# Decoder layer on eight cores: FFN2's residual rows from transposes, a smaller and later LayerNorm row load, and a weight ring of 20 slots

## The chip, the cores and the metric

One Trainium2 chip, 8 cores, one launch. Every core runs the same program on its own 64 prompt tokens (with the 128 tokens before them) and its own 4 sample tokens. The metric is the device time of the slowest core in microseconds.

## The reference, cut to what matters

All in float32, model width 1024, FFN width 2816:

```
def ffn_half_step(x, w1, w3, w2, g, b):
    return layer_norm(ALPHA * x + 0.5 * swiglu(x, w1, w3, w2), g, b)
...
hp = ffn_half_step(xp, ffn1_w1[l], ffn1_w3[l], ffn1_w2[l], ln1_g[l], ln1_b[l])
mp, pu, pk, pv = mixer_prompt(hp, w_in[l], pool_w_grp[l], ...)
hp = layer_norm(ALPHA * hp + mp, ln2_g[l], ln2_b[l])
xp = ffn_half_step(hp, ffn2_w1[l], ffn2_w3[l], ffn2_w2[l], ln3_g[l], ln3_b[l])
```

The mixer is one input projection, a pooling branch, a sliding-window attention branch, gates and an output projection. The same is done for the sample tokens. `h2`, the output of the second layer norm, is needed twice by FFN2: as the input of its matmuls and, multiplied by ALPHA, as the residual that is added before the third layer norm.

## The kernel before, in words

**Weights.** All weights are cut into 174 units of 128x1024 float32 (512 KB each), numbered in the order in which TensorE uses them: 66 for FFN1, then k, v, q, pool, gates, branch outputs, `w_out`, and 66 for FFN2 (44 for its two up projections, 22 for the down projection). SyncE loads unit after unit into the ring `raw`, which has `RING` = 16 slots. Before the load of unit u it waits until the unit 16 places earlier has been split by VectorE (`lo_done`), or used by TensorE if that unit is used as it is.

**Splitting.** Most units are multiplied as a high and a low part: ScalarE copies `raw` to `split_hi` (line 543), VectorE subtracts to get `split_lo` (line 753), and TensorE does two or three matmuls with them. There are 5 slots for split units, so ScalarE splits unit u + 5 when TensorE is done with unit u. K, v, q and one unit of FFN2 are used unsplit.

**Layout.** FFN1 works with channels on partitions and tokens in columns (196 columns, lines 1102 to 1105). From q on, most units are matmuls with 68 rows of tokens (64 prompt, 4 sample) and 512 output columns, three for each 128 channels (lines 1110, 1111, 1112), so six a unit. Where channels are needed on partitions again, TensorE transposes through `transposes` (line 1148) into a PSUM bank.

**PSUM banks.** The list `FILLS` names everything that fills a bank, in order, with the engine that empties it; fill n uses bank n mod 5 and `begin` makes TensorE wait until fill n - 5 has been emptied.

**FFN2.** The 2816 hidden channels are done in six chunks (`CHUNKS`), each a gate part `g2_c` (4 units) and an up part `u2_c` (4 units), then `hid_t` is made and turned (`ht{c}`). The down projection has two halves of 11 units. The output rows then go through layer norm 3 on VectorE.

**Residual rows.** After layer norm 2 the normalised rows `tok` (before gain and bias) are transposed, and gain and bias are applied per channel to give `h2`. The residual in rows is made apart from that: in FFN2, at the units `H2_ROWS_AT`, VectorE computes `tok2 = tok * g2` and `tok2 += b2` with gain and bias rows that stand in `ln_rows` for every token row (line 1003). `ln_rows` holds four rows (gain and bias of layer norms 2 and 3) broadcast to 68 partitions; GpSimd issues its load after FFN1's last hidden tile (line 475). The two rows of layer norm 3 are used at the very end (lines 1025 and 1033).

**Order.** Each engine's program is written out by hand, unit by unit: `after(u)` says what ScalarE or VectorE does beside the splits once TensorE is at unit u.

Of the kernel before, what the change touches and what calls it, by code (L numbers as in the profile page):

```python
# [72 lines left out]
PARTS = UNITS - len(WHOLE)  # L73
RING = 16
PIECES = (4, 2, 2)
# [8 lines left out]

LAST = len(CHUNKS) - 1

FILLS = [(f"{n}{f}", "V") for f in range(NF) for n in "gu"]
# [3 lines left out]
FILLS += [(n, "A" if n[:2] == "h1" else "V") for n in ("po0", "ao0", "h1t0", "h1t1", "po1", "mt0", "ao1", "wo0", "mt1", "wo1a", "wo1b", "h2t0", "h2t1")]  # L91
for _c in range(len(CHUNKS)):
    FILLS += [(f"g2_{_c}", "A")] + [(f"ht{_c - 1}", "V")] * (0 < _c < LAST) + [(f"u2_{_c}", "V")]
FILLS += [(n, "V") for n in ("down2_0", f"ht{LAST - 1}", f"ht{LAST}", "down2_1a", "down2_1b")]
# [25 lines left out]
ROOM = [[n for n in range(UNITS) if PUT_OFF.get(n, n) == u] for u in range(UNITS)]  # L120
H2_ROWS_AT = (U_D2 - 11, U_D2 - 7)
HT_AT = {1: LAST - 1, 4: LAST}

# [67 lines left out]
def program(nc, a, out):  # L191
    ctx = ExitStack()
    with ctx:
        def sb(name, shape, dt=F32, where=None):
            return (where or ctx).enter_context(nc.sbuf_tensor(name, shape, dt))
# [9 lines left out]
        vecs = sb("vecs", [P, sum(VEC_COLS.values())])  # L205
        ln_rows = sb("ln_rows", [N, 4, D])
        std = sb("std", [P, T])
# [43 lines left out]
        with ExitStack() as att_mem:  # L251
# [10 lines left out]
            wins = sb("wins", [P, NG, NG, LINE], F32, att_mem)  # L262
        hid2 = sb("hid2", [P, NF, 2, N], F32R)
        psum = ctx.enter_context(nc.psum_tensor("psum", [P, 8, 512], F32))

# [85 lines left out]
        h2_done = sem("h2_done")  # L351
        h2_row = sem("h2_row")
        h2_pair = sem("h2_pair")
# [104 lines left out]
        def _(pool):  # L458
# [7 lines left out]
            for f in range(NF):  # L466
                if f == SIDE_AT:
# [6 lines left out]
                    .then_inc(hid_done, 1)  # L474
            pool.dma_start(ln_rows[:, :, :].rearrange("p i d -> p (i d)"), a["ln_rows"].broadcast_to([N, 4 * D])) \
                .then_inc(rows_in, 16)
            pool.wait_ge(side_in, 16 * SIDE_DMAS)
# [49 lines left out]
            for c0, n, at in ((0, OWN, BUF), (OWN, DS, LINE - DS)):  # L527
                pool.tensor_tensor(z[:, :, c0:c0 + n], z[:, :, c0:c0 + n], line[:, :, at:at + n], ALU.subtract) \
                    .then_inc(z_done, 1)


        @block.scalar
        def _(s):
# [60 lines left out]
            def after(u):  # L594
# [78 lines left out]
                elif u < U_F2:  # L673
# [11 lines left out]
                    if u == U_F2 - 1:  # L685
# [8 lines left out]
                        s.activation(x2[:, 4:KD, 0, 0:N], h2[:, 4:KD, :], ACT.Copy).then_inc(h2_hi_done, 1)  # L694
                elif u < U_D2:
                    for c, (_, width) in enumerate(CHUNKS):
                        u0, n = first_unit(f"g2_{c}")
# [42 lines left out]
        def _(v):  # L740
# [136 lines left out]
            def after(u):  # L877
# [118 lines left out]
                elif u < U_D2:  # L996

                    for i, op in enumerate((ALU.mult, ALU.add)):
                        if u == H2_ROWS_AT[i]:
                            v.wait_ge(rows_in, 16)  # L1000
                            if i:
                                v.wait_ge(h2_row, 1)
                            v.tensor_tensor(tok2[:, :], (tok, tok2)[i][:, :], ln_rows[:, i, :], op).then_inc(h2_row, 1)
                    for c, (_, width) in enumerate(CHUNKS):
# [8 lines left out]
                else:  # L1013
# [3 lines left out]
                    if u == U_D2 + NF // 2 + 2:  # L1017
                        v.wait_ge(h2_row, 2)
                        row_stats(tok2, 0, HALF, "down2_0")
                    if u == UNITS - 1:  # L1020
                        last_stats(tok2, u, D2_LAST, 1)
                        v.wait_ge(bn_done, 2)
                        for n in range(2):
                            cols = slice(n * HALF, (n + 1) * HALF)
                            v.scalar_tensor_tensor(out=tok2[:, cols], in0=tok2[:, cols], scalar=bn_mv[:, 0:1],
                                                   in1=ln_rows[:, 2, cols], op0=ALU.subtract, op1=ALU.mult) \
                                .then_inc(scaled, 1)
                        v.wait_ge(row_std_done, 2)
                        step(v.reciprocal(row_std[:, :], row_std[:, :]))
                        for n in range(2):  # L1030
                            cols = slice(n * HALF, (n + 1) * HALF)
                            v.wait_ge(scaled, n + 1)
                            v.scalar_tensor_tensor(out=tok2[:, cols], in0=tok2[:, cols], scalar=row_std[:, 0:1],
                                                   in1=ln_rows[:, 3, cols], op0=ALU.mult, op1=ALU.add) \
                                .then_inc(y_done, 1)
# [47 lines left out]
        def _(pe):  # L1083
# [252 lines left out]

            for c, (_, width) in enumerate(CHUNKS):
                for name in (f"g2_{c}", f"u2_{c}"):
                    u0, n = first_unit(name)
# [88 lines left out]
def laid_out(inputs):  # L1428
# [7 lines left out]
    vecs = np.concatenate([ln, x["pool_scale"][0].reshape(NG, P).T, by_row], axis=1)  # L1436
    ln_rows = np.concatenate([x[f"ln{i}_{n}"][0] for i in (2, 3) for n in "gb"])[None]
    grp_w = np.ascontiguousarray(x["pool_w_grp"][0].transpose(1, 0, 2))
# [41 lines left out]
```

## Time and profile before

| what | value |
|---|---|
| time, median of 2 runs | 370.08 us (347.36 and 392.79) |
| the profiled execution | 347.96 us |
| its span, slowest core (core 1) | 346.0 us |
| spans of all cores | 343.4 to 346.0 us |
| TensorE busy in that span | 332.8 us, 96% |
| granted TensorE clock, core 1 | 0.993 |

The span runs from the first to the last instruction of the core; the execution's own time is 1.96 us longer. Engines overlap, so their busy times are not added. A profile counts an engine as busy while an instruction is in it; a wait shows as idle time, with what ended it.

### The profile page before, as it was taken

What the parts mean: (1) busy time and instruction counts of PE and PEld (TensorE: products, weight loads), DVE (VectorE), ACT (ScalarE), POOL (GpSimd) and SP (SyncE); (2) the same over time, 40 slices, a digit from 0 to 9 for tenths busy, and PEclk for the clock granted to TensorE, in tenths of its full rate; (3) what the DMA queues carried; (4) which work ended last, traced back from release to release, by engine and by line L of the source; (5) the groups of instructions that cost most, each with busy time, mean ns of one, the idle gap of its engine ahead of it and who ended that gap; (6) DMA issues with size and microseconds to landing.
All of it is one profiled execution on the core that took longest, in us unless ns stands there. A gap on an engine that the chain in (4) does not pass through costs nothing.

```text
span 346.0 us, 5407 instructions; the slowest of 8 cores (343.4 to 346.0 us)
## 1 busy us (share of the span) xinstructions
PE 332.8 (96%) x2002; PEld 277.4 (80%) x2002; DVE 276.8 (80%) x378; ACT 229.1 (66%) x342; POOL 41.5 (12%) x64
## 2 busy tenths in 40 slices
PE   6899999999999999999999999999999999999990
PEld 5799999999999999999946656678556665775990
DVE  2589777777777666678698998999999989998954
ACT  3697666676666654454357796985688887889720
POOL 0012111111151401054100910000000000000000
PEclk9999999999999999999999999999999999999997
DMA  6999999999789699866079999999499999999900
GB/s 156 311 339 339 313 313 358 336 342 286 226 254 314 230 226 331 287 166 215 12 226 300 325 347 347 333 300 330 150 283 334 346 340 344 306 326 346 326 14 32
DMA packets 28578, 95.23 MB, mean 275 GB/s; under 512 B 3772, under 2 KB 5724, under 8 KB 28484
## 3 DMA queue, kind: packets, MB, share of 16 engines
q1 hardware_dynamic: 28104, 92.65, 82.6%
q0 software_dynamic: 448, 2.23, 2.6%
q8 instruction: 16, 0.26, 0.3%
q14 instruction: 10, 0.08, 0.1%
HBM read 94.26 MB, written 0.61 MB: 274 GB/s over the span
## 4 chain that ended last, share of the span: by engine, by line
PE 87%; DVE 7%; DMA 2%; issue 1%; SPq 1%; ACT 0%; DVEq 0%; ACTq 0%
PE psum L1105 28%; PE psum L1104 13%; PE psum L1110 12%; PE psum L1111 12%; PE psum L1112 12%; DVE split_lo L753 4%; PE psum L1102 3%; PE psum L1123 3%; DMA act<-in_x 2%; PE psum L1215 2%; PE psum L1103 1%; PE psum L1169 1%; PE psum L1148 1%; SPq L428 1%; DVE rot_s L850 1%
## 5 line engine op out<-in xcount | busy, mean ns | idle before, releaser
L753 DVE TENSOR_TENSOR split_lo<-raw,split_hi 128x1024 fp32r<-128x1024 f32 x164 | 198.1, 1236 | 42.8 <-ACT split_hi L543 42.6
L543 ACT ACTIVATE split_hi<-raw 128x1024 fp32r<-128x1024 f32 x164 | 171.9, 1056 | 38.8 <-PE psum L1112 22.7
L1105 PE MATMUL psum<-x,split_hi 128*128 128x392 f32 x308 | 95.9, 371 | 0.0
L1104 PE MATMUL psum<-x,split_lo 128*128 128x196 f32 x308 | 80.9, 263 | 2.1 <-DVE x L1067 2.1
L1104 PEld LDWEIGHTS psum<-x,split_lo 128*128 128x128 f32 x308 | 60.4, 196 | 3.2 <-issue 3.2
L1105 PEld LDWEIGHTS psum<-x,split_hi 128*128 128x128 f32 x308 | 59.6, 194 | 0.0
L1110 PE MATMUL psum<-split_hi,x 128*68 128x512 f32 (+2 forms) x134 | 52.2, 389 | 0.0
L1111 PE MATMUL psum<-split_hi,x 128*68 128x512 f32 (+2 forms) x134 | 51.1, 381 | 0.0
L1112 PE MATMUL psum<-split_lo,x 128*68 128x512 f32 (+2 forms) x134 | 50.9, 380 | 0.0
L1105 PE MATMUL psum<-hid,split_hi 128*128 128x392 f32 x168 | 49.4, 362 | 0.0
L1104 PE MATMUL psum<-hid,split_lo 128*128 128x196 f32 x168 | 42.8, 255 | 0.0
L555 ACT ACTIVATE half<-psum 128x196 f32<-128x196 f32 x44 | 14.6, 331 | 29.5 <-PE psum L1105 29.5
L1104 PEld LDWEIGHTS psum<-hid,split_lo 128*128 128x128 f32 x168 | 32.1, 191 | 0.0
L1105 PEld LDWEIGHTS psum<-hid,split_hi 128*128 128x128 f32 x168 | 31.6, 188 | 0.0
L1110 PEld LDWEIGHTS psum<-split_hi,x 128*68 128x68 f32 (+1 forms) x134 | 18.6, 139 | 11.4 <-issue 0.9
L473 POOL TENSOR_TENSOR hid<-prod,hid 128x196 fp32r<-128x196 f32 x22 | 15.8, 716 | 99.6 <-ACT hid L587 99.6
L1112 PEld LDWEIGHTS psum<-split_lo,x 128*68 128x68 f32 (+1 forms) x134 | 18.6, 139 | 10.9
L1111 PEld LDWEIGHTS psum<-split_hi,x 128*68 128x68 f32 (+1 forms) x134 | 18.6, 139 | 10.3 <-issue 0.6
L1110 PE MATMUL psum<-split_hi,hid 128*68 128x256 f32 (+1 forms) x66 | 21.0, 318 | 0.0
L1111 PE MATMUL psum<-split_hi,hid 128*68 128x256 f32 (+1 forms) x66 | 20.9, 317 | 0.0
L1112 PE MATMUL psum<-split_lo,hid 128*68 128x256 f32 (+1 forms) x66 | 20.9, 317 | 0.0
L1102 PE MATMUL psum<-x,split_hi 128*128 128x392 f32 x44 | 15.4, 349 | 1.2 <-DVE x L1067 1.2
(211 smaller groups left out, 362.4 us busy)
## 6 DMA issues: line engine op xcount, KB each, us to landing
raw<-in_w SPq DMA_DIRECT2D x171, 512.0 KB, 10.7
ln_rows<-in_ln_rows POOLq DMA_DIRECT2D x1, 1088.0 KB, 12.2
raw<-in_w SPq DMA_DIRECT2D x4, 256.0 KB, 8.0
act<-in_x SPq DMA_DIRECT2D x4, 196.0 KB, 5.9
consts<-in_consts POOLq DMA_DIRECT2D x1, 657.0 KB, 6.0
raw<-in_w SPq DMA_DIRECT2D x4, 128.0 KB, 4.9
out_y<-tok SPq DMA_DIRECT2D x2, 136.0 KB
grp_w<-in_grp_w POOLq DMA_DIRECT2D x1, 256.0 KB, 10.4
```

The source lines that it names most:

```text
L473: pool.tensor_tensor(hid[:, f, 1, :], prod[:, f % 2, :], hid[:, f, 0, :], ALU.subtract) \
L543: s.activation(split_hi[:, i % SPLITS], raw[:, u % RING], ACT.Copy).then_inc(hi_done, 1)
L555: s.activation(low_half(name), psum[:, bank_of(name), T:2 * T], ACT.Copy).then_inc(half_done, 1)
L753: v.tensor_tensor(split_lo[:, i % SPLITS], raw[:, unit_of(i) % RING], split_hi[:, i % SPLITS], ALU.subtract).then_inc(lo_done, 1)
L1102: pe.matmul(both, hi, x, start=True, stop=False)
L1104: pe.matmul(part, lo, x[:, 0, :], start=False, stop=False)
L1105: return pe.matmul(both, hi, x, start=False, stop=last)
L1110: pe.matmul(o, x[:, 0, :], hi, start=first, stop=False)
L1111: pe.matmul(o, x[:, 1, :], hi, start=False, stop=False)
L1112: return pe.matmul(o, x[:, 0, :], lo, start=False, stop=last)
L1123: ins = pe.matmul(psum[0:N, bank_of(name), 0:cols], x(k), raw[:, u % RING, at:at + cols], start=k == 0, stop=k == kn - 1)
L1215: ins = pe.matmul(psum[:, bank_of(name), 0:T + GB], raw[:, u % RING, k * P:(k + 1) * P], act[:, k, :], start=k == 0, stop=k == KD - 1)
```

## The change

Four things are done:

- The ring has 20 slots. SyncE may load four units (2 MB) further ahead.
- `ln_rows` holds only the two rows of layer norm 3 (8 KB a partition in place of 16 KB). It lies in memory that the attention buffers used, so GpSimd issues its load after the attention output and the pooled values are done, behind all its other work, and not behind FFN1's last hidden tile. VectorE waits for it only in the last layer norm.
- VectorE's two operations that made the residual rows are gone.
- Before chunk 3 of FFN2 (`ROWS_C`), TensorE transposes the eight `h2` tiles into two PSUM banks (`h2r0`, `h2r1`), and ScalarE copies them to `tok2`. They are two more fills in the list of banks, so all later fills stand two banks further.

```
-RING = 16
+RING = 20
...
+ROWS_C = 3
...
 for _c in range(len(CHUNKS)):
+    if _c == ROWS_C:
+        FILLS += [("h2r0", "A"), ("h2r1", "A")]
     FILLS += [(f"g2_{_c}", "A")] + [(f"ht{_c - 1}", "V")] * (0 < _c < LAST) + [(f"u2_{_c}", "V")]
...
-H2_ROWS_AT = (U_D2 - 11, U_D2 - 7)
...
-        ln_rows = sb("ln_rows", [N, 4, D])
...
         hid2 = sb("hid2", [P, NF, 2, N], F32R)
+        ln_rows = sb("ln_rows", [N, 2, D])
...
-            pool.dma_start(ln_rows[:, :, :].rearrange("p i d -> p (i d)"), a["ln_rows"].broadcast_to([N, 4 * D])) \
-                .then_inc(rows_in, 16)
             pool.wait_ge(side_in, 16 * SIDE_DMAS)
...
+            pool.wait_ge(att_done, 1)
+            pool.wait_ge(z_done, 2)
+            pool.dma_start(ln_rows[:, :, :].rearrange("p i d -> p (i d)"), a["ln_rows"].broadcast_to([N, 2 * D])) \
+                .then_inc(rows_in, 16)
...
                 elif u < U_D2:
+                    if u == first_unit(f"g2_{ROWS_C}")[0]:
+                        s.wait_ge(h2_rows, 1)
+                        for n in range(2):
+                            s.activation(tok2[:, n * HALF:(n + 1) * HALF], psum[0:N, bank_of(f"h2r{n}"), :], ACT.Copy) \
+                                .then_inc(act_evac, 1)
...
-                    for i, op in enumerate((ALU.mult, ALU.add)):
-                        if u == H2_ROWS_AT[i]:
-                            v.wait_ge(rows_in, 16)
-                            if i:
-                                v.wait_ge(h2_row, 1)
-                            v.tensor_tensor(tok2[:, :], (tok, tok2)[i][:, :], ln_rows[:, i, :], op).then_inc(h2_row, 1)
...
-                        v.wait_ge(h2_row, 2)
+                        wait_emptied(v, "h2r1")
                         row_stats(tok2, 0, HALF, "down2_0")
...
                         v.wait_ge(bn_done, 2)
+                        v.wait_ge(rows_in, 16)
...
             for c, (_, width) in enumerate(CHUNKS):
+                if c == ROWS_C:
+                    for h in range(2):
+                        transposes(f"h2r{h}", [h2[:, 4 * h + j, :] for j in range(4)], h2_rows if h else None)
```

TensorE between the last unit of `u2_2` and the first of `g2_3`, the kernel before (names: output tile, then stationary and moving input):

```order
L1110 MATMUL psum<-split_hi,x 68x512
L1111 MATMUL psum<-split_hi,x 68x512
L1112 MATMUL psum<-split_lo,x 68x512
L1110 MATMUL psum<-split_hi,x 68x512
L1111 MATMUL psum<-split_hi,x 68x512
L1112 MATMUL psum<-split_lo,x 68x512
```

The same place in the changed kernel, where the helper lines have moved by five:

```order
L1115 MATMUL psum<-split_hi,x 68x512
L1116 MATMUL psum<-split_hi,x 68x512
L1117 MATMUL psum<-split_lo,x 68x512
L1153 MATMUL psum<-consts,h 68x128 x8
L1115 MATMUL psum<-split_hi,x 68x512
L1116 MATMUL psum<-split_hi,x 68x512
```

Eight transposes stand between two units; nothing is removed from TensorE.

ScalarE in chunks 2 and 3 of FFN2, the kernel before (`silu` is the end of a gate part, `hid` the high part of a turned chunk):

```order
L560 ACTIVATE hid<-psum 128x4x68
L543 ACTIVATE split_hi<-raw 128x1024 x7
L702 ACTIVATE silu<-psum 68x512
L543 ACTIVATE split_hi<-raw 128x1024
L560 ACTIVATE hid<-psum 128x4x68
```

The same place in the changed kernel:

```order
L565 ACTIVATE hid<-psum 128x4x68
L548 ACTIVATE split_hi<-raw 128x1024 x4
L704 ACTIVATE tok<-psum 68x512 x2
L548 ACTIVATE split_hi<-raw 128x1024 x3
L712 ACTIVATE silu<-psum 68x512
L548 ACTIVATE split_hi<-raw 128x1024
```

Two copies of 68x512 stand between the fourth and the fifth of seven splits, with three splits behind them before the next gate part is evacuated.

## Rows read from the trace of the kernel before

**Rows 1.** The page: span, and busy time of two engines.

```profile
span 346.0 us, 5407 instructions; the slowest of 8 cores (343.4 to 346.0 us)
...
PE 332.8 (96%) x2002; PEld 277.4 (80%) x2002; DVE 276.8 (80%) x378; ACT 229.1 (66%) x342; POOL 41.5 (12%) x64
```

**Rows 2.** The page: chain that ended last, by engine.

```profile
PE 87%; DVE 7%; DMA 2%; issue 1%; SPq 1%; ACT 0%; DVEq 0%; ACTq 0%
```

**Rows 3.** All waits of PE, core 1, 12 to 336 us: total, times, longest.

```profile
PE psum L1104 <- DVE x L1067: 0.7, 1, 0.7
PE psum L1289 <- DVE vT L840: 0.2, 1, 0.2
```

**Rows 4.** Stretches, core 1: busy us (instructions) by engine, clock, DMA share, GB/s.

```profile
167.00:174.00 7.00, 7.00 (x43) 6.79 (x42) 6.06 (x20) 1.66 (x5) 0.00 (x0) 1.00 0.20 64
184.00:208.00 24.00, 23.73 (x126) 14.86 (x125) 23.43 (x33) 20.32 (x36) 9.15 (x14) 1.00 1.01 325
208.00:240.00 32.00, 32.00 (x192) 22.55 (x190) 30.34 (x39) 25.19 (x33) 0.00 (x0) 1.00 1.00 329
240.00:246.00 6.00, 6.00 (x43) 4.56 (x42) 5.33 (x15) 3.45 (x8) 0.00 (x0) 1.00 0.73 255
246.00:260.00 14.00, 14.00 (x61) 8.08 (x60) 13.48 (x14) 10.83 (x12) 0.00 (x0) 1.00 0.74 220
260.00:320.00 60.00, 60.00 (x300) 38.60 (x299) 56.01 (x56) 49.24 (x56) 0.00 (x0) 1.00 1.01 334
```

**Rows 5.** Chain of core 1 around `h1`'s row transposes: start, us, what.

```profile
219.58 0.24 PE psum L1112
219.81 0.87 PE psum L1148 x8
220.69 0.23 PE psum L1110
```

**Rows 6.** Line 1148 by form: duration ns min/median/max, first and last start.

```profile
L1148 PE MATMUL psum<-consts,h x8: 272/272/273, 219.7 to 220.4; 128*68 128x128 f32 x8
```

**Rows 7.** ScalarE in time order where chunk 3 begins: start, us [idle before, releaser].

```profile
278.13 1.06 ACT L543 ACTIVATE split_hi<-raw 128x1024 fp32r<-128x1024 f32 x1 [0.32 <-PE psum L1112]
279.52 1.06 ACT L543 ACTIVATE split_hi<-raw 128x1024 fp32r<-128x1024 f32 x1 [0.32 <-PE psum L1112]
```

**Rows 8.** Line 683, ScalarE's copy of `h1` rows from PSUM.

```profile
L683 ACT ACTIVATE tok<-psum x2: 585/590/594, 222.1 to 222.6; 68x512 f32<-68x512 f32 x2
```

**Rows 9.** Tile `ln_rows`: who uses it, its load, and the landing.

```profile
L1003 DVE TENSOR_TENSOR tok<-tok,ln_rows x2: 1216/1218/1219, 293.2 to 299.2; 68x1024 f32<-68x1024 f32 x2
...
L475 POOL DMA_DIRECT2D ln_rows<-in_ln_rows x1: 553/553/553, 119.1 to 119.1; - x1
...
DMA to landing us min/median/max: 12.2/12.2/12.2
```

**Rows 10.** DMA queues, 119 to 131 us: packets, MB, share of 16 engines.

```profile
q1 hardware_dynamic: 410, 1.50, 48.0%
q0 software_dynamic: 96, 1.11, 38.0%
```

**Rows 11.** SyncE's waits for a free slot of the ring.

```profile
SPq L438 <- DVE split_lo L753: 199.6, 137, 4.7
```

**Rows 12.** ScalarE waiting for weights, core 1, whole span.

```profile
ACT split_hi L543 <- DMA raw<-in_w: 1.0, 2, 0.6
```

**Rows 13.** The same and VectorE's last wait, core 2, from 246 us on.

```profile
ACT split_hi L543 <- DMA raw<-in_w: 3.3, 5, 1.2
DVE tok L861 <- PE psum L1112: 2.6, 1, 2.6
```

**Rows 14.** VectorE at the end, core 1, in time order.

```profile
328.58 4.61 DVE L753 TENSOR_TENSOR split_lo<-raw,split_hi 128x1024 fp32r<-128x1024 f32 x4
336.81 0.42 DVE L861 SCALAR_TENSOR_TENSOR tok<-tok,psum 68x256 f32<-68x256 f32 x1 [3.62 <-PE psum L1112]
```

**Rows 15.** Spans and clocks of three cores.

```profile
core 1: 346.0 us, clock 0.993
core 2: 345.4 us, clock 0.982
core 3: 343.4 us, clock 0.992
```

More of the change, by code:

```diff
@@ L351, in program @@
         h2_done = sem("h2_done")
-        h2_row = sem("h2_row")
+        h2_rows = sem("h2_rows")
         h2_pair = sem("h2_pair")
@@ L1025, in after @@
                             v.scalar_tensor_tensor(out=tok2[:, cols], in0=tok2[:, cols], scalar=bn_mv[:, 0:1],
-                                                   in1=ln_rows[:, 2, cols], op0=ALU.subtract, op1=ALU.mult) \
+                                                   in1=ln_rows[:, 0, cols], op0=ALU.subtract, op1=ALU.mult) \
                                 .then_inc(scaled, 1)
@@ L1033, in after @@
                             v.scalar_tensor_tensor(out=tok2[:, cols], in0=tok2[:, cols], scalar=row_std[:, 0:1],
-                                                   in1=ln_rows[:, 3, cols], op0=ALU.mult, op1=ALU.add) \
+                                                   in1=ln_rows[:, 1, cols], op0=ALU.mult, op1=ALU.add) \
                                 .then_inc(y_done, 1)
@@ L1436, in laid_out @@
     vecs = np.concatenate([ln, x["pool_scale"][0].reshape(NG, P).T, by_row], axis=1)
-    ln_rows = np.concatenate([x[f"ln{i}_{n}"][0] for i in (2, 3) for n in "gb"])[None]
+    ln_rows = np.concatenate([x[f"ln{i}_{n}"][0] for i in (3,) for n in "gb"])[None]
     grp_w = np.ascontiguousarray(x["pool_w_grp"][0].transpose(1, 0, 2))
```

## The prediction

> **What bounds the kernel now.** I read the page first, then the chain of waits, then the waits of each engine, then the stretches. The page shows TensorE busy for 332.8 of 346.0 us [rows 1]. A busy TensorE proves little alone, since matmuls overlap, so the chain comes next: 87% of it is TensorE and 2% DMA [rows 2]. The question for this change is whether TensorE ever stands and waits for weights or for a helper. Between 12 and 336 us it waits twice, 0.9 us together, neither time for weights [rows 3]. So what counts is the work that TensorE is given; whatever makes other engines or the transfers lighter can return at most what TensorE waits for today.
>
> The stretches show how near the others are. From 184 to 208 us VectorE is busy for 23.43 of 24 us and TensorE falls short by 0.27; from 260 to 320 us VectorE is busy for 56.01 of 60 and TensorE for all 60 [rows 4]. The transfers are full from 184 to 240 and from 260 to 320 us (share 1.00 and 1.01), and have room in between: shares of 0.73 over 6 us and 0.74 over 14 us, which is 1.6 + 3.6 = 5.3 us in which the ring is full and no transfer is wanted [rows 4]. In FFN2 a unit takes TensorE 1.39 us (the distance of two splits, each released by TensorE's last matmul on a unit [rows 7]). At 334 GB/s [rows 4] its 0.524 MB take 1.57 us to load. The ring therefore runs down: in 60 us TensorE uses 43 units and 38 arrive. On core 1 ScalarE, which asks first for new weights, waited only 1.0 us in the whole span [rows 12]; on core 2 it waited 3.3 us late in FFN2 [rows 13]. TensorE waits on neither, since it works five splits behind ScalarE: VectorE still stood idle for 3.62 us on core 1 and 2.6 us on core 2 before the last output columns [rows 13, 14]. So the weights arrive just in time, with a few us in hand, and the fast execution doesn't pay for them.
>
> **Part 1, the eight transposes on TensorE.** The kernel already does this very thing to `h1`: eight transposes of 128x68 tiles into two banks, between two units. There the chain gives them 0.87 us from the last matmul before to the first after [rows 5]. In the changed kernel they stand between units in a stretch in which TensorE has no idle time, so all of it is on the path: **+0.87 us**. Bounds: not below 0.80, since the time is that of instructions and not of a wait that could vanish (my estimate, some 8% off the measured chain); above, if none of the eight overlapped, 8 x 0.272 = 2.18 us [rows 6]. I take 0.87, as the shapes and the place between units are the same.
>
> The trace has a measured block of eight, and its pitch is 0.11 us a transpose [rows 5]. The Trainium skill (TensorE: Matmul & The Clock Gate, Part 4: PE-mode transpose) says that one transpose was measured at about 275 ns in one kernel's context, for a 128x128 bf16 tile; by that the eight would cost 2.2 us and the sum would be 350.2. The single duration in the trace is like that, but the block isn't eight times it.
>
> **Part 2, bank waits.** The two new fills wait for the fifth fill before them, which are `ht0` and `u2_1`, emptied a chunk ago. Behind them `g2_3` waits for `g2_2`, whose evacuation ended before `u2_2` began. `g2_4` waits for `h2r0`, which ScalarE copies a whole chunk (8 units, 11 us) earlier. Nothing: 0.
>
> **Part 3, ScalarE.** Its wait for the transposes stands behind the split that began at 278.13, which ends at 279.19. The transposes are done by about 278.0 + 0.9 = 278.9, so the wait is over when ScalarE comes to it. The two copies take 2 x 0.59 = 1.18 us [rows 8] and end at about 280.4. The next split began at 279.52 when TensorE was done with the unit [rows 7]; that moves 0.87 us on, to 280.39. Queued behind the copies are the splits, and VectorE and then TensorE wait for those; with five slots these stand several units ahead, so even a delay of a microsecond is covered. If that cover were gone, it would cost at most the 1.18 us of the copies. 0, with 0.3 us as an allowance upwards.
>
> **Part 4, VectorE.** Two operations of 1.218 us go, 2.4 us [rows 9]. They lie at 293 and 299 us, where TensorE waits for nothing [rows 3]. Their removal gives slack, not time: 0. The cover of the 184 to 208 us stretch, where VectorE is nearly the bound, is untouched. The last layer norm keeps its operations; its new wait is for a load issued some 120 us before: 0.
>
> **Part 5, the load of `ln_rows`.** It was 1088 KB, issued at 119.1 us, landed 12.2 us later [rows 9], and took 38.0% of 16 engines over 12 us [rows 10], so 4.6 us of the transfers' time. It fell where the ring was full and cost nothing. Now half of it is moved to the point where the attention output is done, some us before the block at 219.81 us [rows 5], whose neighbours already read it; that is inside the stretch with share 1.00 [rows 4]. Price to the weight stream: half of 4.6 is 2.3 us; at worst, if nothing else moved while it was under way, half of 12.2 us, 6.1. GpSimd waits for the attention output before it issues, but nothing stands behind it there, and its half microsecond of issuing is removed at 119 us.
>
> **Part 6, the ring.** SyncE waits 199.6 us in total for free slots [rows 11], so four more are used. They are filled while the ring is full, before 174 us (share 0.20 at 167 to 174 [rows 4]), and are worth 4 x 1.57 = 6.3 us of transfers in hand from then on. The load of part 5 takes 2.3 to 6.1 of these, and the 5.3 us of room at 240 to 260 us pays it back nearly or wholly. So at the end of FFN2 weights should be some 5 to 6 us earlier than before. As TensorE waits for none today, the time gains 0. On core 2 the waits of 3.3 us should disappear.
>
> The sum, against the profiled execution: 347.96 + 0.87 = **348.8 us**. That execution is 0.6 us over the faster of the two runs shown (347.36), and far below their median of 370.08, which lies midway to a run of 392.79 whose cause no row here shows. I predict the undisturbed time.
>
> **The rivals.** (a) *The ring pays.* Weights come just in time [rows 12, 13], and another execution, with slower transfers, could starve TensorE. For it: 5 us of ScalarE's and TensorE's margin is all there is. Against: all eight cores end within 2.6 us, and the core with most DMA waits isn't the slowest [rows 15]. In an execution like the one profiled the gain is bounded by TensorE's own waits of 0.9 us, most of it at the start and unreachable; if the 0.6 us between the two lower times were such starvation, the result would be 348.8 - 0.6 = 348.2. Faster by over 2% would need typical executions to lose 7 us to weights, which no row shows.
>
> (b) *The late load starves TensorE.* GpSimd's transfer shares the 16 engines with the weights just where the ring runs down. It decides from the point where its price exceeds the room at 240 to 260 us, the four slots and the idle time of VectorE at the end: 5.3 + 6.3 + 2.6 = 14.2 us. The worst price above is 6.1. Were the price of the whole old load doubled by the full queue, 24 us, TensorE would lose about 10 us: 358.6, slower. The trace speaks against it, as the old load took 4.6 us of the transfers' time.
>
> Of that load the rows show 12.2 us from issue to landing. The Trainium skill (DMA: Bandwidth & Descriptors, Anatomy of one DMA) has about 2.0 us plus bytes / 436 GB/s for a transfer from GpSimd; by this the old one would be 4.6 us and the new one 3.3, well inside the bounds above. The trace's landing is far over the page's figure; its share of the engines is near it.
>
> (c) *The transposes cost their full durations,* or stall the matmuls behind them: +2.2 us and 0.3 from part 3 give 350.4.
>
> (d) *The ring isn't deeper where it counts,* since the transfers are saturated before the slots fill. The margins of core 2 then stay, and the time is the forecast's, 348.8.
>
> **How the numbers follow.** Forecast, with (d), 348.2 to 349.6: 0.74. (a) as a small gain, 347.0 to 348.2: 0.10; as a gain over 2%: 0.04. (c) 349.6 to 350.6: 0.09. (b): 0.03. The range 346.8 to 350.8 holds the forecast, the small gain and (c), with 0.2 us beyond these at each end for the scatter between runs, of which two differ by 0.6: over 8 in 10. Over 2% either way (7 us, about what a measurement of this kernel can tell from no change): faster 0.04, slower 0.03, within 0.93.
>
> **What would show it.** Eight transposes as one block of 0.87 us in the chain at about 279 us; no wait of TensorE at `g2_3` or `g2_4`; two ScalarE copies of 0.59 us behind the split at 278 us and the next split some 0.9 us later than before; VectorE's busy time down by 2.4 us; `ln_rows` issued before 219 us and landed before 230; no wait of ScalarE for weights after 260 us on any core; SyncE's last weight load about 4 units (5.5 us) earlier. The prediction is wrong if TensorE waits for weights in either kernel, if the block is much over 1 us, or if the granted clock of a core differs.

## The result, and the profile after

The changed kernel takes 349.32 us (median of 42 runs), the kernel before 348.52 us (median of 41 runs beside them). The ratio is 1.0027 with an interval of 1.0019 to 1.0035: the change costs 0.93 us, 0.66 to 1.22. Both kernels have a few executions near 392 us; the comparison leaves them out, and the 370.08 us shown for before is halfway between one of those and an ordinary one.

The profiled execution took 349.73 us. Its page, with span, busy times and the chain by engine, answers to [rows 1, 2]:

```profile
span 347.7 us, 5424 instructions; the slowest of 8 cores (345.3 to 347.7 us)
...
PE 333.0 (96%) x2010; PEld 277.9 (80%) x2010; DVE 275.3 (79%) x376; ACT 230.0 (66%) x344; POOL 40.2 (12%) x64
...
PE 86%; DVE 7%; DMA 2%; issue 1%; SPq 1%; ACT 0%; DVEq 0%; ACTq 0%
```

TensorE has eight instructions more and the chain is shared out as before. The span is 1.7 us longer, which is more than the 0.93 us of the ratio; where the rest is stands further down. The stretches of core 1 (us, busy us and instructions of PE, PEld, DVE, ACT, POOL, clock, DMA share, GB/s) answer to [rows 4]:

```profile
167.00:174.00 7.00, 7.00 (x44) 7.00 (x44) 5.22 (x18) 2.34 (x5) 0.25 (x2) 1.00 0.12 25
208.00:240.00 32.00, 31.84 (x187) 22.28 (x188) 30.41 (x37) 25.98 (x33) 0.57 (x1) 1.00 0.99 325
240.00:246.00 6.00, 6.00 (x49) 5.13 (x48) 5.26 (x17) 2.62 (x7) 0.00 (x0) 1.00 0.99 356
246.00:260.00 14.00, 14.00 (x59) 7.89 (x58) 13.48 (x13) 11.19 (x12) 0.00 (x0) 1.00 0.76 212
260.00:320.00 60.00, 60.00 (x305) 38.92 (x304) 53.69 (x53) 49.14 (x58) 0.00 (x0) 1.00 1.00 336
```

The 0.16 us that TensorE lacks from 208 us on are the end of its wait for `vT`, which in before lies just ahead of 208 us. Otherwise it is busy all the time in these stretches in both kernels. The share from 240 to 246 us, 0.73 before, is 0.99 now, but most of this is a shift: core 1 of the changed kernel is 0.84 us later by then (below), and the room in the transfers lies that much later too. The same 20 us of work, before and then after (counted 0.84 us later), compare fairly:

```profile
240.00:260.00 20.00, 20.00 (x102) 12.63 (x101) 18.81 (x28) 14.28 (x19) 0.00 (x0) 1.00 0.74 231
```

```profile
240.84:260.84 20.00, 20.00 (x102) 12.64 (x101) 18.81 (x28) 14.31 (x19) 0.00 (x0) 1.00 0.82 255
```

The share rises from 0.74 to 0.82. On the mean of eight cores the transfers stand still for 4.1 us of this stretch in before and for 2.9 in the changed kernel; with the late load and 16 slots (an experiment below) it is 2.9 as well. So it is the late load that is paid back there, and not the deeper ring. VectorE has 2.3 us less to do from 260 to 320 us.

TensorE's waits from 12 to 337 us answer to [rows 3]:

```profile
PE psum L1107 <- DVE split_lo L1068: 1.2, 1, 1.2
PE psum L1109 <- DVE x L1072: 0.9, 1, 0.9
PE psum L1294 <- DVE vT L850: 0.2, 1, 0.2
```

The first two lie at the start of FFN1, before anything that was changed. There is none at `g2_3`, at `g2_4` or for weights. The new block in the chain (start, us), and ScalarE around it in time order, answer to [rows 5] and [rows 7, 8]:

```profile
278.82 0.87 PE psum L1153 x8
```

```profile
278.92 1.06 ACT L548 ACTIVATE split_hi<-raw 128x1024 fp32r<-128x1024 f32 x1 [0.32 <-PE psum L1117]
279.88 1.06 ACT L704 ACTIVATE tok<-psum 68x512 f32<-68x512 f32 x2
281.18 1.06 ACT L548 ACTIVATE split_hi<-raw 128x1024 fp32r<-128x1024 f32 x1 [0.24 <-PE psum L1117]
```

The block costs what `h1`'s did. The copies start when the split ends, take 1.06 us for both, and ScalarE is idle for 0.24 us before the next split: TensorE, not ScalarE, sets when that begins. It begins 2.26 us after the one before, where it was 1.39: 0.87 us later.

The late load and the ring, core 1 (the tile's load: ns, start; then the time from issue to landing; then the queues from 214 to 226 us with packets, MB and share; then that stretch), to be held against [rows 9, 10]:

```profile
L533 POOL DMA_DIRECT2D ln_rows<-in_ln_rows x1: 574/574/574, 214.9 to 214.9; - x1
...
DMA to landing us min/median/max: 9.9/9.9/9.9
```

```profile
q1 hardware_dynamic: 827, 3.01, 79.8%
q0 software_dynamic: 96, 0.56, 19.9%
```

```profile
214.00:226.00 12.00, 12.00 (x61) 7.62 (x60) 11.59 (x15) 10.42 (x14) 0.57 (x1) 1.00 1.00 298
```

The same stretch of the kernel before:

```profile
214.00:226.00 12.00, 12.00 (x61) 7.60 (x60) 11.67 (x13) 10.81 (x14) 0.00 (x0) 1.00 0.99 334
```

In 12 us at 334 GB/s before brought 4.01 MB of weights, after 3.01 MB. The 1.0 MB that are missing are 3.0 us of transfers, though the load itself has only 0.56 MB: its bytes moved more slowly than those of the weights did. Over all eight cores, each counted from the same point of its work, it is 4.03 and 3.07 MB.

The last wait of VectorE on core 2 from 246 us on answers to [rows 13], and SyncE of core 1 in time order shows where the weight loads end:

```profile
DVE tok L871 <- PE psum L1117: 3.6, 1, 3.6
```

```profile
247.82 58.84 SPq L440 DMA_DIRECT2D raw<-in_w  x45
306.85 1.10 SPq L446 DMA_DIRECT2D out_u_tail<-line  x1
```

The kernel before, the second of these two rows:

```profile
312.42 1.18 SPq L444 DMA_DIRECT2D out_u_tail<-line  x1
```

On core 2 the row for weights (3.3 us before) is gone, and no core of the changed kernel waits for weights after 100 us. SyncE is through with the weight loads 5.6 us earlier. I also followed each unit from its landing to ScalarE's split of it: the last unit (173) lands 7.5 us before its split on core 1 where it was 1.3, and 7.9 on core 2 where it was 0.0. I call this its lead; the mean of eight cores is 8.5 us where it was 1.4.

### The profile page after: what moved, and what is told of

Its sections match the earlier page's. It is cut to its first block, busy times and chain, and to the rows that moved or that the text cites. A ratio compares the mean times of both kernels' runs of the same rounds, so it can differ in the third digit from the quotient of the medians.

```text
span 347.7 us, 5424 instructions; the slowest of 8 cores (345.3 to 347.7 us)
## 1 busy us (share of the span) xinstructions
PE 333.0 (96%) x2010; PEld 277.9 (80%) x2010; DVE 275.3 (79%) x376; ACT 230.0 (66%) x344; POOL 40.2 (12%) x64
## 4 chain that ended last, share of the span: by engine, by line
PE 86%; DVE 7%; DMA 2%; issue 1%; SPq 1%; ACT 0%; DVEq 0%; ACTq 0%
PE psum L1110 27%; PE psum L1109 13%; PE psum L1115 12%; PE psum L1116 12%; PE psum L1117 12%; DVE split_lo L763 4%; PE psum L1107 3%; PE psum L1128 3%; DMA raw<-in_w 2%; PE psum L1220 2%; PE psum L1108 1%; PE psum L1153 1%; PE psum L1174 1%; SPq L430 1%; DVE rot_s L860 1%
## 5 line engine op out<-in xcount | busy, mean ns | idle before, releaser
L1115 PEld LDWEIGHTS psum<-split_hi,x 128*68 128x68 f32 (+1 forms) x134 | 18.6, 139 | 11.3 <-issue 0.9
L475 POOL TENSOR_TENSOR hid<-prod,hid 128x196 fp32r<-128x196 f32 x22 | 15.2, 692 | 101.0 <-ACT hid L592 101.0
```

Of the source, the lines that this page charges most:

```text
L475: pool.tensor_tensor(hid[:, f, 1, :], prod[:, f % 2, :], hid[:, f, 0, :], ALU.subtract) \
L1115: pe.matmul(o, x[:, 0, :], hi, start=first, stop=False)
```

## Where the 1.7 us of the span come from

I split the span of core 1 at two marks that both kernels have: the start of GpSimd's sixth low part of an FFN1 hidden tile (the first mark), and the start of TensorE's last matmul. After:

```profile
45.04 0.61 POOL L475 TENSOR_TENSOR hid<-prod,hid 128x196 fp32r<-128x196 f32 x1 [4.06 <-ACT hid L592]
...
338.85 0.28 PE L1117 MATMUL psum<-split_lo,hid 128*68 128x256 f32 x1
```

Before:

```profile
44.20 0.61 POOL L473 TENSOR_TENSOR hid<-prod,hid 128x196 fp32r<-128x196 f32 x1 [4.06 <-ACT hid L587]
...
337.20 0.28 PE L1112 MATMUL psum<-split_lo,hid 128*68 128x256 f32 x1
```

From mark to mark it is 293.81 us against 293.00: 0.81 us, the price of the block. The other 0.84 us lie before 45 us, in a part that the change doesn't touch. Below I use the mean of all eight cores, counted to the end of that matmul (0.28 us more), as the **middle stretch**: 293.84 and 293.05 us, 0.79 apart. Each mean is from one execution, whose cores lie up to 0.5 us from each other, so a difference of 0.1 us between two means says nothing. The first mark lies anywhere from 41.6 to 44.2 us on the cores of before and from 42.7 to 45.0 after; the time is that of the slowest core, so it takes in this scatter.

## The experiments

My theory: the whole change costs its eight transposes and nothing else, since TensorE waits for nothing that the other three parts make lighter. The rivals: the ring returns something; the late load costs something; the price of the block is another than its pitch; and, for the span's 1.7 us, that the change disturbed the start.

| kernel | time, us | ratio to before (interval) | middle stretch, us |
|---|---|---|---|
| before | 348.52 | 1 | 293.05 |
| changed | 349.32 | 1.0027 (1.0019 to 1.0035) | 293.84 |
| `e1_vrows_ring19` | 348.95 | 1.0005 (0.9990 to 1.0021) | 292.95 |
| `e2_ring16` | 349.29 | 1.0026 (1.0011 to 1.0041) | 293.82 |
| `e3_transposes_twice` | 350.33 | 1.0064 (1.0045 to 1.0083) | 294.74 |
| `e4_ring12` | 351.62 | 1.0101 (1.0073 to 1.0128) | 295.70 |
| `e5_ring12_early_rows` | 351.84 | 1.0119 (1.0082 to 1.0155) | 295.74 |
| `e6_changed_warm` | 348.09 | 0.9994 (0.9983 to 1.0006) | 293.70 |
| `e7_before_warm` | 346.92 | 0.9973 (0.9959 to 0.9987) | 292.85 |
| `e8_ring14` | 349.55 | 1.0033 (1.0017 to 1.0049) | 293.82 |

The first four experiments ran on one chip, beside 23 runs of before (median 348.42), the others on a second one beside 29 (348.29). The differences of the text are taken from the ratios.

**The change without its transposes.** VectorE makes the residual rows as before; all four rows are loaded late, and the ring has 19 slots, as 20 don't fit in memory beside them.

```
-RING = 20
+RING = 19
...
-        ln_rows = sb("ln_rows", [N, 2, D])
+        ln_rows = sb("ln_rows", [N, 4, D])
...
-                    if u == first_unit(f"g2_{ROWS_C}")[0]:
...
+                    for i, op in enumerate((ALU.mult, ALU.add)):
+                        if u == H2_ROWS_AT[i]:
...
-                if c == ROWS_C:
-                    for h in range(2):
-                        transposes(f"h2r{h}", [h2[:, 4 * h + j, :] for j in range(4)], h2_rows if h else None)
```

> The changed kernel with the residual rows made as before: no transposes of h2, no ScalarE copies, VectorE's two operations and all four rows of ln_rows back (16 KB a partition, 1088 KB, loaded late as in the changed kernel), and a ring of 19 slots, as 20 don't fit beside the larger rows. Theory (all of the added time is the eight transposes on TensorE, ring and late load are worth nothing): the time of the kernel before, ratio 1.000 within 0.001, TensorE's work from its 64th matmul to its last 0.87 us shorter than in the changed kernel. Rival 1 (the start or the tail of the changed kernel became slower, by the other layout or the longer queue of loads): ratio 1.002 to 1.003. Rival 2 (the ring pays): ratio 0.998 or less.

The ratio is 1.0005, interval 0.9990 to 1.0021: the loss is gone, and the middle stretch is that of before to 0.1 us. The tile `ln_rows` there, line 1007 being VectorE's two operations (duration ns, first and last start), and its load:

```profile
L1007 DVE TENSOR_TENSOR tok<-tok,ln_rows x2: 1214/1214/1215, 294.1 to 300.1; 68x1024 f32<-68x1024 f32 x2
...
L532 POOL DMA_DIRECT2D ln_rows<-in_ln_rows x1: 572/572/572, 215.0 to 215.0; - x1
...
DMA to landing us min/median/max: 13.9/13.9/13.9
```

The two operations cost no time where they are, and a load twice as large as that of the change, landing after 13.9 us in the full stretch, costs none either. So what the changed kernel loses hangs on the transposes and their copies.

**The ring back at 16 slots,** all else as changed.

```
-RING = 20
+RING = 16
```

> The changed kernel with 16 slots. Theory: the time of the changed kernel, ratio to the kernel before 1.0027 (+0.9 us); weights at the end of FFN2 arrive 4 x 1.57 = 6.3 us later than with 20 slots, so 1 us ahead of ScalarE on core 1, and ScalarE waits for weights on some cores for 0 to 5 us in total while TensorE waits for none. Rival (late load hurts without the deeper ring): TensorE waits in FFN2 and the ratio is 1.005 or more. Rival (the ring pays with 20): this one is slower than 1.0027 by what it paid.

1.0026 against 1.0027, and the same middle stretch. Four slots more return nothing, and the late load costs nothing even without them. The lead of unit 173 on core 1 is 3.3 us here and 7.5 us with 20 slots, 4.2 more. One core misleads, since its start differs too: the means of eight cores are 2.5 and 8.5 us, 6.0 more, near the 6.3 that I gave the four slots. I had expected a lead of 1 us on core 1 here and waits of ScalarE of up to 5 us on some cores. It waits on none, so the late load took nothing from the weights of FFN2's end.

**The transposes done twice.** Before chunk 3 the eight are repeated into the same banks before the copies.

```
-                        transposes(f"h2r{h}", [h2[:, 4 * h + j, :] for j in range(4)], h2_rows if h else None)
+                        transposes(f"h2r{h}", [h2[:, 4 * h + j, :] for j in range(4)])
+                    for h in range(2):
+                        for j in range(4):
+                            k = 4 * h + j
+                            ins = pe.transpose(psum[0:N, bank_of(f"h2r{h}"), j * P:(j + 1) * P], h2[:, k, :], ident)
+                    ins.then_inc(h2_rows, 1)
```

> The changed kernel with the eight transposes done twice into the same two banks. Theory: a block of 16 of 1.74 us in the chain, ratio 1.0052 (+1.8 us over the kernel before, +0.87 over the changed one). Rival (each transpose costs its full 0.272 us when they come in a long row): block of over 3 us, ratio 1.008. Rival (it isn't the transposes that cost, but breaking the row of units, the bank waits or ScalarE's wait): ratio as the changed kernel, 1.0027.

The chain of core 7:

```profile
278.37 0.87 PE psum L1153 x8
279.24 0.87 PE psum L1349 x8
280.11 0.23 PE psum L1115
```

The second eight take 0.87 us like the first; the middle stretch grows by 0.90 us and the ratio by 0.0037, 1.3 us, with intervals (together some 0.7 us either way) that hold 0.9. The price is linear, 0.109 us a transpose.

The Trainium skill (TensorE: Matmul & The Clock Gate, Part 4: PE-mode transpose) has about 275 ns for one transpose in a kernel. Eight by that are an estimate of 2.2 us. The chain has 0.87 for eight and 1.74 for sixteen, so the measurement decides: 275 ns is like the duration of one, not its share of a row of them.

**Twelve slots,** to take the cover away that the forecast named.

```
-RING = 20
+RING = 12
```

> The changed kernel with 12 slots, to find where the ring begins to cost. Theory: the lead of weights over ScalarE at the end of FFN2 is 7.5 us with 20 slots and falls by 1.57 us a slot, so it would be -5.1 us; VectorE's idle time before the last columns (3.6 us) hides part, TensorE waits some 1.5 to 2.5 us late in FFN2, ratio 1.007 to 1.010. Rival (the ring refills elsewhere, depth doesn't matter): 1.0027. Rival (it also starves between 184 and 250 us, where the late load of ln_rows falls): 1.012 or more, with waits of ScalarE for weights there.

The ratio is 1.0101, 2.6 us over that of the changed kernel. ScalarE waits 6.5 to 16.2 us for weights on the eight cores, TensorE 0 to 3.2 us for low parts, 1.3 us on average, a little under the 1.5 to 2.5 that I had expected; the middle stretch grows by 1.86 us. Waits of core 4 (engine, line, releaser: us, times, longest):

```profile
ACT split_hi L548 <- DMA raw<-in_w: 16.2, 32, 1.5
...
PE psum L1115 <- DVE split_lo L763: 3.2, 5, 1.0
```

And one place in TensorE's time order where it starves:

```profile
323.24 0.42 PE L1115 MATMUL psum<-split_hi,hid 128*68 128x512 f32 x1 [1.01 <-DVE split_lo L763]
```

Of 16.2 us that ScalarE waits, TensorE loses 3.2: the split slots between them take up the rest. All of these waits of TensorE lie behind 310 us, where the ring has run down, and not at the load.

**Fourteen slots,** for the point from which it decides.

```
-RING = 20
+RING = 14
```

> The changed kernel with 14 slots. Theory: each slot is worth 1.57 us of lead; with 12 slots the eight cores lost 0 to 3.2 us and on average 1.9 us of TensorE's time, so 2 slots (3.1 us) more bring all but the latest core back to no loss: ScalarE waits for weights up to 6 us in total, TensorE 0 to 0.3 us, ratio 1.0027 to 1.004. Rival (the loss is a matter of 320 to 335 us only, or not of slots): ratio 1.008 or more.

ScalarE waits up to 5.6 us, TensorE only on one of the eight cores, 0.7 us (core 6), where I had expected at most 0.3:

```profile
ACT split_hi L548 <- DMA raw<-in_w: 5.6, 10, 0.9
...
PE psum L1115 <- DVE split_lo L763: 0.7, 1, 0.7
```

The middle stretch is that of 16 slots, 293.82 us. The edge lies between 14 and 12 slots, with one core just over it at 14; the 16 of the kernel before have some 2 slots, 3 us by my estimate, in hand even with the late load.

**Twelve slots, the load early.** `ln_rows` (two rows) has memory of its own again and is loaded behind FFN1's last hidden tile.

```
+            pool.dma_start(ln_rows[:, :, :].rearrange("p i d -> p (i d)"), a["ln_rows"].broadcast_to([N, 2 * D])) \
+                .then_inc(rows_in, 16)
             pool.wait_ge(side_in, 16 * SIDE_DMAS)
...
-            pool.wait_ge(att_done, 1)
-            pool.wait_ge(z_done, 2)
-            pool.dma_start(ln_rows[:, :, :].rearrange("p i d -> p (i d)"), a["ln_rows"].broadcast_to([N, 2 * D])) \
-                .then_inc(rows_in, 16)
```

> As the 12-slot kernel, but the two rows of ln_rows are loaded early, behind FFN1's last hidden tile, into memory of their own. Theory (the late load does cost the weight stream some 3 us of transfers, but the room at 246 to 252 us, where the ring is full even with 12 slots, pays it back): the lead of weights between 215 and 245 us is 2 to 4 us larger than with 12 slots and the late load, the end of FFN2 is unchanged, TensorE still waits 0 to 3 us there and the ratio is that of the 12-slot kernel, 1.010 within 0.002. Rival (the late load is what starves the small ring): ratio 1.003 to 1.005.

Here the late load should have been felt, and it wasn't: 1.0119 against 1.0101, middle stretch 295.74 against 295.70, TensorE's waits for low parts 1.2 us against 1.3 on the mean of eight cores. The two ratios are uncertain by some 1.6 us between them, and the profiled execution, 355.18 us, is 3.3 us over the next, so only the rival's 1.003 to 1.005 is excluded by the times. The leads say more. Unit 111 arrives 5.0 us ahead of its split with the early load and 2.0 with the late one (means of eight cores), 3 us of difference. By unit 130 both have 2 us, and at unit 173 both have none. What happens in between shows on core 4, whose first mark is at 46.0 us with the early load and at 44.0 with the late one, so the windows are set 2 us apart to hold the same work. The load early:

```profile
242.00:262.00 20.00, 20.00 (x99) 12.41 (x98) 18.82 (x27) 14.90 (x19) 0.00 (x0) 1.00 0.73 223
```

The same core and work with the load late:

```profile
240.00:260.00 20.00, 20.00 (x99) 12.43 (x98) 18.84 (x27) 14.90 (x19) 0.00 (x0) 1.00 0.86 269
```

With the ring further ahead SyncE finds no free slot for part of that stretch and the transfers stand; with the late load they use 2.6 us of that time. Eight cores together say the same for every version: from 165 to 216 us behind the first mark, a stretch that takes in the load and this room, the weights moved are 15.0 MB in before, 15.0 to 15.2 MB with the late load and 20, 16, 14 or 12 slots, and 15.0 MB even where the late load has all four rows, which took 1.9 MB of weights out of the full stretch. So the load of two rows costs 3.0 us of transfers, and the room ahead of FFN2's full stretch pays them back. In the version with four rows 0.8 us of room are left, of 4.1 in before.

**Dummy matmuls at the start, in the changed kernel and in before.** All cores show long matmuls from some point between 5 and 11 us on, and the first mark scatters. Twelve matmuls on a finished tile stand ahead of the first unit in place of nine, three ahead of each later piece of `x`, five ahead of the second unit. They add nothing to any output.

```
-WARM, LN2_WARM, H2_WARM = 9, 12, 4
+WARM, LN2_WARM, H2_WARM = 12, 12, 4
+FIRST_WARM = {(0, 2): 3, (0, 4): 3, (0, 6): 3, (1, 0): 5}
...
+                keep_warm(prod[:, 0, 0:P], FIRST_WARM.get((u, k), 0))
```

> The changed kernel with more dummy matmuls at the start: 12 in place of 9 before the first unit, 3 before each of the three later pieces of x, 5 before the second unit, so that TensorE has less idle time until 14 us. Theory on the level of the time (all cores need the same 293.8 us from the sixth hidden tile on, so the slowest core is the one with the longest start, and a start is long where the granted clock is at half until 13 to 19 us): with TensorE kept busy the clock stays at the full level from about 5 us on, the starts shorten by 0 to 2 us and their spread shrinks, ratio to the kernel before 0.997 to 1.000 against the changed kernel's 1.0027. Rival (the start is set by the arrival of x and of the first units, not by the clock): ratio 1.002 to 1.004, by up to 0.5 us slower where dummy matmuls delay real ones.

> The same dummy matmuls in the kernel before. Theory: faster than the kernel before by what the changed kernel with them gains over the changed kernel, ratio 0.994 to 0.998, so the fastest kernel of the study. Rival (the start is set by arrivals): ratio 0.999 to 1.002.

Both gain: the changed kernel goes from 1.0027 to 0.9994, which is 1.15 us (some 0.5 either way), and before from 1 to 0.9973, 0.94 us (0.45 to 1.43). The second is **the fastest kernel of the study, 346.92 us, and beats both**. In the profiled executions its spans (core, us, mean clock), three of eight:

```profile
core 0: 343.9 us, clock 0.992
core 1: 343.4 us, clock 0.991
core 2: 344.2 us, clock 0.994
```

Two cores of the changed kernel:

```profile
core 1: 347.7 us, clock 0.977
...
core 3: 346.0 us, clock 0.993
```

Two cores of the changed kernel with the dummy matmuls:

```profile
core 0: 343.7 us, clock 0.995
core 1: 345.9 us, clock 0.992
```

In 24 executions of the two warmed kernels no core has a mean clock under 0.987, while the slowest core of before has 0.984 or less in 34 of 46 ordinary executions beside the experiments. The scatter between the cores shrinks, but doesn't go. In the profiled execution of the warmed kernel before the eight cores end within 0.8 us and the first mark stands at 42.1 to 42.6 us. Over its 12 executions the distance from the first core to end to the last is 1.7 us in the median, where before has 2.7. The warmed changed kernel has 2.1 where the changed one has 2.6, and its first mark still lies anywhere from 41.4 (core 0) to 43.6 us (core 1), though no matmul is long: that spread, which I had expected to shrink, is hardly smaller. Ahead of that mark TensorE waits 0.7 us for `x` on its core 0 and 2.2 us on its core 1, so the arrival of `x` is the likely rest of the scatter; no experiment tests it. The two warmed kernels differ by 0.0021 in the ratio, 0.73 us, and by 0.85 us in the middle stretch: that is the block again.

## Why the prediction was right and where it was wrong

**The base of the sum was wrong.** The sum was made on one profiled execution, 347.96 us, and taken as the level of the kernel before. Over 41 runs that level is 348.52, 0.56 us higher, and the whole miss of 0.5 us (348.8 against 349.32) is this step. Read as a change against the measured before, 348.8 says +0.3 us where 0.93 was measured; read against the 370.08 that was shown, it says a gain of 21 us that doesn't exist. What sets the level is in part the clock of the first 17 us, which I did not ask about, though I read the clocks of three cores. In the 46 ordinary executions of before beside the experiments, the slowest core has a median span of 346.3 us and mostly a low mean clock; the profiled one had 346.0 us on a core with 0.993. With the clock held up, the level falls by 0.94 us. Whether the clock made this one execution's 0.56 us is likely and not shown, as no trace of a slower execution of before is kept. The two ordinary times at hand (347.36 and 347.96) were too few to give a level to 0.2%. A forecast of the change, before plus 0.87, would have held wherever the level was. One of the forecast's own signs of being wrong did appear, a core with another granted clock: core 1 has 0.977 where it had 0.993. It belongs to the start, and the forecast had no term for that.

**Part 1, the transposes: right, and it is all there is.** Forecast +0.87, measured 0.93 by the ratio, 0.79 by the middle stretch, 0.87 in the chain. Rival (c), 2.2 us, falls with the block's 0.87 us and with the doubled one's 1.74.

**Part 2, bank waits: right.** None at `g2_3` or `g2_4`.

**Part 3, ScalarE: right.** The copies took 1.06 us and not 1.18, and the next split came 0.87 us later, as TensorE did. The allowance of 0.3 us wasn't used.

**Part 4, VectorE: no time, right; the size a little off.** Its busy time fell by 2.3 us from 260 to 320 us, but only by 1.5 us over the span, not 2.4: other operations took longer elsewhere, which of them I did not follow. That the two operations cost nothing where they lay was shown by the version that keeps them.

**Part 5, the late load: right in the time, and its price is in the bounds.** Issued at 214.9 us and landed at 224.8, it took 3.0 us of the weights' transfers (forecast 2.3 to 6.1). Half the bytes didn't halve the landing: 9.9 us for 12.2. Rival (b) needed over 14.2 us. With 12 slots, where the price could have reached TensorE, the early load was no faster.

The Trainium skill (DMA: Bandwidth & Descriptors, Issuing engines are not separate DMA queues) says that transfers issued by different engines run on the same 16 DMA engines and interleave. The trace agrees: GpSimd's load has 19.9% of the engines and the weights 79.8% in those 12 us, and the weights fall from 4.01 to 3.01 MB.

**Part 6, the ring: right in the time, the lead a little low.** The lead of the last unit grew by 6.2 us on core 1, but by 7.1 us on the mean of eight cores (forecast 5 to 6). Four slots gave 6.0 of these, and the version with 16 slots has 1.1 us more than before even with the late load. The block delays every later use of a weight by 0.87 us, which would account for most of that 1.1 and which the forecast left out. ScalarE's waits on core 2 went, the loads ended 5.6 us earlier, and none of it is time: the ratios with 16 and 20 slots are 1.0026 and 1.0027. Rival (a) is thereby excluded down to some 0.6 us by the times (the two intervals together) and to some 0.1 us by the middle stretch, and (d) as well, since the ring did get deeper.

## What to carry over

Put a forecast as a difference, and ask how many executions the level rests on: on eight cores the time is that of the slowest, and one profile can lie half a microsecond beside the median of an unchanged kernel. A buffer deeper than its leanest stretch needs is worth nothing, and how much is in hand shows when it is shrunk until the bounding engine itself waits (here on one core with 14 slots, on seven with 12), not in the waits of others. Before you compare a window of two executions, line them up by the same instruction: a core that starts 2 us later shows other work in the same window. A block of short instructions on the engine that bounds the kernel costs its pitch in full, so work moved there must free more than this on the path.

## What the runs showed of the hardware

**The clock at the start.** Core 1 of the changed kernel, TensorE in time order (start, us, idle before):

```profile
6.77 0.36 PE L1110 MATMUL psum<-x,split_hi 128*128 128x392 f32 x1
...
8.36 0.50 PE L1109 MATMUL psum<-x,split_lo 128*128 128x196 f32 x1 [1.23 <-DVE x L1072]
8.66 0.58 PE L1110 MATMUL psum<-x,split_hi 128*128 128x392 f32 x1
...
14.37 0.69 PE L1107 MATMUL psum<-x,split_hi 128*128 128x392 f32 x1 [1.22 <-DVE split_lo L1068]
```

The first 20 us of that core, then of core 3 of the warmed kernel before, and a matmul there:

```profile
0.00:20.00 20.00, 14.17 (x61) 12.97 (x62) 9.33 (x16) 10.71 (x17) 0.20 (x4) 0.74 0.85 255
```

```profile
0.00:20.00 20.00, 16.76 (x112) 16.27 (x113) 9.46 (x17) 10.71 (x18) 0.20 (x4) 1.00 0.86 252
...
14.17 0.36 PE L1106 MATMUL psum<-x,split_hi 128*128 128x392 f32 x1
```

On core 1 of the changed kernel the 128x392 matmul at 6.77 us takes 0.36 us: TensorE is at 2.4 GHz. It has by then waited 1.4 us for `x`, waits 1.2 us again, and from 8.66 us on such a matmul takes 0.58 us: the clock has gone to 1.2 GHz. On core 1 of before it is at 0.58 us after the first such wait. On the eight cores of before the last such long matmul starts at 11.3 to 16.6 us, on those of the changed kernel at 14.5 to 18.5. In both warmed kernels no core has any. On the cores of these two kernels a later return of the full clock mostly goes with a later first mark: 11.3 and 12.9 us with 41.9 and 41.6, 17.4 and 18.5 us with 45.0 and 44.8. The clock column is coarser than the durations: it shows 1.00 for the first 20 us of core 1 of before, whose 128x392 matmuls take 0.58 us up to 16.4 us. The changed kernel's later recovery in that one profile is no effect of the change that I could find; the profile of the version with 16 slots has it from 11.4 to 19.4 us.

**The landing time in a full stretch.** GpSimd's load landed 9.9 us (544 KB; 9.3 to 10.8 over the cores) and 13.9 us (1088 KB; 12.8 to 16.5) after its issue among full weight transfers, and 12.2 us after it for 1088 KB at 119 us with room beside it. So the second 544 KB are 4.0 us, which leaves 5.9 us for the first. For 0.56 MB of this load the weights lost 1.0 MB, and for 1.1 MB they lost 1.9.
